# Building the expert gates of a PEER layer in steps beside the products, with one-hot rows made four tokens at a time and a third activations buffer

### Which function is being tuned?

```python
def peer(x, w_pq, sub_k1, sub_k2, u_emb, v_emb):
    q = (xt @ w_pq).reshape(T, PEER_HEADS, 2, PEER_HALF)
    s1 = jnp.einsum('thd,hkd->thk', q[:, :, 0], sub_k1)
    s2 = jnp.einsum('thd,hkd->thk', q[:, :, 1], sub_k2)
    v1, i1 = lax.top_k(s1, PEER_TOPK)
    v2, i2 = lax.top_k(s2, PEER_TOPK)
    cand = (v1[..., :, None] + v2[..., None, :])
    cidx = (i1[..., :, None] * N_KEYS + i2[..., None, :])
    sc, sel = lax.top_k(cand, PEER_TOPK)          # over the 256 pairs
    eidx = jnp.take_along_axis(cidx, sel, axis=-1)
    gates = jax.nn.softmax(sc, axis=-1)
    # per token t and chosen expert e:
    act = jax.nn.gelu(einsum('cd,ced->ce', xc, u_emb[ic]))
    return einsum('ce,ced->cd', gc * act, v_emb[ic])
```

### Which lines change?

G is built over the 48 steps of u0, u1 and u2 by a table instead of by generators that run at two steps per product. Step s is the product s mod 16 of u(s div 16). The routing of block 1 is spread over steps 1 to 20; the one-hot rows of block 0 (32 quads of four tokens) go into steps 7 to 22, two quads each, those of block 1 into steps 27 to 34, four quads each. A one-hot row for one token was one VectorE instruction with a compare and a multiply (128 x 128); now one instruction compares four tokens (128 x 512) and a second multiplies by the gates. The looking up takes one compare of 128 x 2048 per index where it took eight of 128 x 256, and its multiply moves to GpSimd. A third activations buffer lets u2 run before G is stored; u0 is gated beside products 7, 9, 11 and 13 of u2. `hid_e_lo` gives way to low halves that are written over the activations.

```diff
+ROUTE_AT = {1: 1, 4: 1, 5: 2, **{s: 1 + (s % 3 == 2) for s in range(6, 21)}}
+MARKS_AT = {0: ((0, 0), (0, 1)), 21: ((1, 0),), 22: ((1, 1),)}
+SUMS_AT, TURN_AT = {2: (0, 0), 3: (0, 1), 23: (1, 0), 24: (1, 1)}, {4: 0, 25: 1}
+QUADS, QUADS_AT = S // 4, {}
+for _i in range(16):
+    QUADS_AT[7 + _i] = range(2 * _i, 2 * _i + 2)
+for _i in range(8):
+    QUADS_AT[27 + _i] = range(QUADS // 2 + 4 * _i, QUADS // 2 + 4 * _i + 4)
+GATE_AT = {0: (7, 9, 11, 13), **{p: (0, 4, 8, 12) for p in range(1, PARTS)}}
...
-        acts = [at(f"acts{i}", PH0 + (32 + 16 * i) * KB, [P, PT, S]) for i in range(2)]
+        ACTS_AT = [PH0 + 32 * KB, PH0 + 48 * KB, PH0 + 16 * KB]
+        acts = [at(f"acts{i}", a, [P, PT, S]) for i, a in enumerate(ACTS_AT)]
+        hid_e = at("hid_e", PH0, [P, PT, S], F32R)
+        hid_of = [[h_hi if i == PARTS - 2 else hid_e, at(f"hid_lo{i}", ACTS_AT[i % 3], [P, PT, S], F32R)] for i in range(PARTS)]
...
# VectorE, before: a token at a time
-                            e.tensor_scalar(hot1[h][:], row("iota"), by_choice[:, 0, t:t + 1], by_choice[:, 2, t:t + 1],
-                                            ALU.is_equal, ALU.mult).then_inc(hot1_in, 1)
-                            if b == 1 and t % 2:
-                                e.tensor_scalar(hot2[h][:], row("iota"), by_choice[:, 1, t:t + 1], None, ALU.is_equal
-                                                ).then_inc(hot2_dve, 1)
# VectorE, after
+            def mark_places(b, i):
+                if (b, i) == (1, 1):
+                    e.wait_ge(hot_mm, QUADS // 2)
+                e.wait_ge(dve_step, own.n)
+                e.tensor_tensor(eq[b][i][:], half_u[i][:].unsqueeze(3).broadcast_to([P, PH, TOPK, TOPK]),
+                                row("iota")[:, 0:TOPK].unsqueeze(1).unsqueeze(1).broadcast_to([P, PH, TOPK, TOPK]), ALU.is_equal
+                                ).then_inc(marked, 1)
...
+            def hot_rows(hot, k, q):
+                return e.tensor_tensor(hot[:], row("iota").unsqueeze(1).broadcast_to([P, 4, N_KEYS]),
+                                       by_choice[:, k, 4 * q:4 * q + 4].unsqueeze(2).broadcast_to([P, 4, N_KEYS]), ALU.is_equal)
...
+            def build_g():
+                units = route_1()
+                for step in range(3 * PT):
+                    if step in SUMS_AT:
+                        sum_of_choices(*SUMS_AT[step])
+                    for _ in range(ROUTE_AT.get(step, 0)):
+                        next(units)
+                    if step == 21:
+                        below_best(1)
+                    for b, i in MARKS_AT.get(step, ()):
+                        mark_places(b, i)
+                    for q in QUADS_AT.get(step + 1, ()):
+                        e.wait_ge(turn_in, q // (QUADS // 2) + 1)
+                        if hot_freed(q) > 0:
+                            e.wait_ge(hot_mm, hot_freed(q))
+                        hot_rows(hots(q)[0], 0, q).then_inc(hot1_in, 1)
+                        if hot2_ready(q)[0] is hot2_dve:
+                            hot_rows(hots(q)[1], 1, q).then_inc(hot2_dve, 1)
+                    for q in QUADS_AT.get(step + 1, ()):
+                        e.wait_ge(hot1_in, q + 1)
+                        e.tensor_tensor(hots(q)[0][:], hots(q)[0][:],
+                                        by_choice[:, 2, 4 * q:4 * q + 4].unsqueeze(2).broadcast_to([P, 4, N_KEYS]), ALU.mult
+                                        ).then_inc(hot1_gated, 1)
                     yield
...
             def u_products(p, gated):
-                if gated is not None:
-                    gate(gated, 0)
-                    gate_rest(gated, 0)
                 for n in range(PT):
+                    if gated is not None and n in GATE_AT[gated]:
+                        gate(gated, GATE_AT[gated].index(n))
+                        gate_rest(gated, GATE_AT[gated].index(n))
                     ahead(f"u{p}", n)
...
# ScalarE
-                    if p >= 2 and n % 4 == 0:
-                        e.wait_ge(hid_lo_in, 4 * (p - 2) + n // 4 + 1)
...
# GpSimd
+            def numbers(b):
+                for i in range(2):
+                    e.wait_ge(marked, 2 * b + i + 1)
+                    e.tensor_tensor(eq[b][i][:], eq[b][i][:], val[:, b, i::2, :].unsqueeze(2).broadcast_to([P, PH, TOPK, TOPK]),
+                                    ALU.mult).then_inc(pick_mul, 1)
+
             for b in range(NB):
+                numbers(b)
                 e.wait_ge(turn_in, b + 1)
...
# SyncE: the stores, then the load of g_part and of a gain, beside u2
+            def store_beside(step):
+                for _ in range(STORE_AT.get(step, 0)):
+                    store_g(stored[0])
+                    stored[0] += 1
+                if STORE_AT.get(step, 0) and stored[0] == S // PT:
+                    for s in range(2):
+                        e.wait_ge(g_out[s], 16 * (S // PT // 2))
+                    load_g(0)
+                    e.wait_ge(hot_mm, QUADS)
+                    load_gain("g_mix_2")
```

More of the change, by code:

```diff
@@ L191, in pair_tiles @@
     return m // 2 % 2, (n, n + 1)
-STORE_AT = {12 + 2 * i: 1 for i in range(8)} | {27 + i: 1 for i in range(5)}
+ROUTE_AT = {1: 1, 4: 1, 5: 2, **{s: 1 + (s % 3 == 2) for s in range(6, 21)}}
[6 more added lines that the diff above has]
+    QUADS_AT[27 + _i] = range(QUADS // 2 + 4 * _i, QUADS // 2 + 4 * _i + 4)
+STORE_AT = {}
+for _s, _qs in QUADS_AT.items():
+    for _q in _qs:
+        if _q % 4 == 3:
+            STORE_AT[_s + 1] = STORE_AT.get(_s + 1, 0) + 1
+GATE_AT = {0: (7, 9, 11, 13), **{p: (0, 4, 8, 12) for p in range(1, PARTS)}}
 class Side:
@@ L272, in build @@
         best_in, pick_exp, picked_in, turn_mm, turn_in = sem("best_in"), sem("pick_exp"), sem("picked_in"), sem("turn_mm"), sem("turn_in")
-        hot1_in, hot2_pool, hot2_dve, hot_mm, stage_in = sem("hot1_in"), sem("hot2_pool"), sem("hot2_dve"), sem("hot_mm"), sem("stage_in")
+        marked, pick_mul = sem("marked"), sem("pick_mul")
+        hot1_in, hot1_gated, hot2_pool, hot2_dve, hot_mm, stage_in = (sem(n) for n in (
+            "hot1_in", "hot1_gated", "hot2_pool", "hot2_dve", "hot_mm", "stage_in"))
         u_sum, u_act, gate_mul, hid_hi_in, hid_lo_in, gf_mul, y_sq = sem("u_sum"), sem("u_act"), sem("gate_mul"), sem("hid_hi_in"), sem("hid_lo_in"), sem("gf_mul"), sem("y_sq")
@@ L367, in build @@
         cand = at("cand", o + 4 * KB, [P, TOPK, TOPK])
-        eq = at("eq", PH0 + 56 * KB, [P, PH, TOPK, TOPK])
+        eq = [[at(f"eq{b}{i}", PH0 + k * KB, [P, PH, TOPK, TOPK]) for i, k in enumerate(ks)] for b, ks in enumerate(((48, 56), (8, 0)))]
         best = at("best", o + 6 * KB, [P, NB, PH, TOPK])
@@ L371, in build, with hots, hot_freed, hot2_ready @@
         half_u = [at(f"half_u{i}", o + (8 - 3 * i) * KB, [P, PH, TOPK], U32) for i in range(2)]
[L372 to L376, removed]
+        picked = at("picked", PH0 + 16 * KB, [P, NB, 3, NE])
+        by_choice = at("by_choice", PH0 + 29 * KB, [P, 3, S])
+        hot1 = [[at(f"hot1_{b}{i}", PH0 + 2 * i * KB, [P, 4, N_KEYS]) for i in range(n)] for b, n in enumerate((4, 8))]
+        hot2 = [[at(f"hot2_{b}{i}", SCR + (16 + 2 * i) * KB if i < 4 else PH0 + (13 + 2 * i) * KB, [P, 4, N_KEYS]) for i in range(n)]
+                for b, n in enumerate((4, 8))]
+        N_HOT = (4, 8)
+        def hots(q):
+            b = q // (QUADS // 2)
+            return hot1[b][q % N_HOT[b]], hot2[b][q % N_HOT[b]]
+        def hot_freed(q):
+            b = q // (QUADS // 2)
+            return max(q - N_HOT[b] + 1, b * (QUADS // 2))
+        def hot2_ready(q):
+            if q < QUADS // 2:
+                return hot2_pool, q + 1
+            k, j = (q - QUADS // 2) // 4, q % 4
+            return (hot2_pool, QUADS // 2 + 2 * k + j + 1) if j < 2 else (hot2_dve, 2 * k + j - 1)
         stage = [at(f"g_stage{i}", SCR + 8 * KB * i, [P, PARTS, PT, PT]) for i in range(2)]
[L378 to L381, removed]
+        gf_row = at("gf_row", PH0 + 16 * KB, [P, D])
+        junk = [at(f"junk{i}", PH0 + 24 * KB + 2 * KB * i, [P, BANK]) for i in range(2)]
         PA = PH0
@@ L731, in tensor_program @@
             score_half(2 * PH - 1)
[L734 to L747, removed]
+            def build_g():
+                for step in range(3 * PT):
+                    if step in TURN_AT:
+                        b = TURN_AT[step]
+                        open_bank(4, (turn_in, b + 1))
+                        e.wait_ge(picked_in, b + 1)
+                        turn(4, [picked[:, b, k, :] for k in range(3)]).then_inc(turn_mm, 1)
+                    for q in QUADS_AT.get(step, ()):
+                        open_bank(side_bank(q), (stage_in, q + 1))
+                        e.wait_ge(hot1_gated, q + 1)
+                        e.wait_ge(*hot2_ready(q))
+                        first, second = hots(q)
@@ L748, in build_g @@
                         for k in range(4):
-                            h = (t4 + k) % N_HOT
```

(132 more changed lines are left out.)

38 lines of the change are left out of this document (6 added, 32 removed).

### What did one profiled run look like?

How to read it: one execution, slowest core, us unless ns; L and a number is a source line. 1 busy time by engine, 2 the same in 40 slices (tenths; PEclk the granted TensorE clock), 3 DMA queues, 4 the chain that set the end, 5 groups by cost and what they waited for, 6 DMA issues and landing times.

```text
span 3384.2 us, 42004 instructions
## 1 busy us (share of the span) xinstructions
PE 3301.6 (98%) x17540; PEld 2822.7 (83%) x17540; DVE 2078.3 (61%) x2551; ACT 1518.6 (45%) x1745; POOL 193.6 (6%) x240
## 2 busy tenths in 40 slices
PE   8989998989999999999999999999999999999999
PEld 7878997878888888888888887788898888888887
DVE  7865799965555546464566656456665555545554
ACT  6754443434343434343443454445444444434442
POOL 1000006730000000000000001000000000000000
PEclk9999999999999999999999999999999999999999
DMA  5434445655555555646566554433545455555554
GB/s 210 161 118 169 161 163 162 212 210 205 194 212 186 198 213 186 223 175 224 187 221 227 186 190 175 159 135 131 196 167 198 174 187 187 196 190 186 186 188 173
DMA packets 101933, 628.03 MB, mean 186 GB/s; under 512 B 9712, under 2 KB 26736, under 8 KB 29296
## 3 DMA queue, kind: packets, MB, share of 16 engines
q1 hardware_dynamic: 101744, 625.34, 51.7%
HBM read 606.43 MB, written 18.87 MB: 185 GB/s over the span
## 4 chain that ended last, share of the span: by engine, by line
PE 91%; DVE 4%; ACT 2%; issue 2%; DMA 1%; POOL 0%; SPq 0%; DVEq 0%; ACTq 0%
PE bank L530 29%; PE bank L531 15%; PE bank L471 14%; PE bank L472 14%; PE bank L473 14%; PE bank L538 1%; PE bank L750 1%; DVE w_lo L1610 1%; ACT w_hi L995 1%; PE bank L641 1%; DVE hot L2063 1%; PE bank L592 0%; POOL small L2423 0%; PE bank L890 0%; PE bank L889 0%
## 5 line engine op out<-in xcount | busy, mean ns | idle before, releaser
L1610 DVE TENSOR_TENSOR w_lo<-w_raw,w_hi 128x2048 fp32r<-128x2048 f32 (+1 forms) x552 | 1263.0, 2288 | 920.0 <-ACT w_hi L995 919.8
L530 PE MATMUL bank<-h,w_hi 128*128 128x512 f32 x4224 | 1502.2, 400 | 13.6 <-DVE w_lo L1610 11.3
L995 ACT ACTIVATE w_hi<-w_raw 128x2048 fp32r<-128x2048 f32 (+1 forms) x552 | 1053.8, 1909 | 673.2 <-PE bank L473 513.7
L531 PE MATMUL bank<-h,w_lo 128*128 128x256 f32 x4224 | 1187.3, 281 | 0.0
L530 PEld LDWEIGHTS bank<-h,w_hi 128*128 128x128 f32 x4224 | 796.4, 189 | 208.8 <-issue 10.4
L531 PEld LDWEIGHTS bank<-h,w_lo 128*128 128x128 f32 x4224 | 800.6, 190 | 0.5
L471 PE MATMUL bank<-w_hi,hid_e_hi 128*128 128x512 f32 x896 | 348.9, 389 | 0.0
L472 PE MATMUL bank<-w_lo,hid_e_hi 128*128 128x512 f32 x896 | 348.6, 389 | 0.0
L473 PE MATMUL bank<-w_hi,hid_e_lo 128*128 128x512 f32 x896 | 348.6, 389 | 0.0
L471 PEld LDWEIGHTS bank<-w_hi,hid_e_hi 128*128 128x128 f32 x896 | 168.2, 188 | 35.0
L473 PEld LDWEIGHTS bank<-w_hi,hid_e_lo 128*128 128x128 f32 x896 | 168.2, 188 | 34.9
(11 more groups left out here) (315 smaller groups left out, 3435.3 us busy)
## 6 DMA issues: line engine op xcount, KB each, us to landing
w_raw<-in_u_cols SPq DMA_DIRECT2D x128, 1024.0 KB, 4.8
w_raw<-in_v_rows SPq DMA_DIRECT2D x128, 1024.0 KB, 4.8
w_raw<-in_w_gu SPq DMA_DIRECT2D x88, 1024.0 KB, 4.8
w_raw<-in_w_down SPq DMA_DIRECT2D x44, 1024.0 KB, 4.8
w_raw<-in_w_gate SPq DMA_DIRECT2D x40, 1024.0 KB, 4.8
w_raw<-in_w_dil SPq DMA_DIRECT2D x24, 1024.0 KB, 4.9
w_raw<-in_w_out SPq DMA_DIRECT2D x16, 1024.0 KB, 4.8
w_raw<-in_w_pq SPq DMA_DIRECT2D x16, 1024.0 KB, 4.8
```

The source lines that it names most:

```text
L530: e.matmul(psum[g.bank[n]][:], hi[:, cut:cut + P], both, start=t == 0, stop=False)
L531: last = e.matmul(psum[g.bank[n]][:, 0:S], lo[:, cut:cut + P], a[:, t, 0, :], start=False, stop=t == g.tiles - 1)
L995: e.activation(w_hi[i % N_SPLIT][:, 0:n], w_raw[i % N_RAW][:, 0:n], ACT.Copy).then_inc(w_hi_in, 1)
L1610: e.tensor_tensor(w_lo[s][:, 0:n], w_raw[i % N_RAW][:, 0:n], w_hi[s][:, 0:n].bitcast(F32), ALU.subtract).then_inc(w_lo_in, 1)
```

### How fast was the old version?

| | |
|---|---|
| time, median of 3 runs | 3383.51 us (3382.53 to 3383.83) |
| the profiled execution: its time, its span | 3385.98 us, 3384.2 us |
| TensorE, VectorE, ScalarE, GpSimd busy | 98%, 61%, 45%, 6% |
| mean granted TensorE clock | 0.991 |
| shares of the chain that ended last | TensorE 91%, VectorE 4%, ScalarE 2%, DMA 1% |
| first products of u0 | from about 451.6 us |
| last matrix of G copied to its stage | 725.9 us |
| first product of u2 | 745.65 us |
| TensorE busy (and granted clock), 500 to 560, 560 to 620, 620 to 680, 680 to 740, 740 to 800, 800 to 860 us | 50.7 (0.94), 54.7 (1.00), 57.9 (1.00), 49.3 (0.99), 54.3 (0.92), 60.0 us (1.00) |
| VectorE busy in the same stretches | 57.8, 58.7, 51.3, 39.8, 36.9, 31.6 us |

### What did the forecast say?

VectorE was taken to set the pace where the change acts. To product 7 of u2: 783 us before; after, 727 of TensorE work plus about 10 and 5, 742. Gain 41 us, so 3342 us, between 3327 and 3364.

### Did it help?

About level: a run takes 0.14% less time than it did.

| | before | after |
|---|---|---|
| time, median of 20 runs each | 3382.88 us (3379.34 to 3386.56) | 3377.93 us (3373.43 to 3382.51) |
| ratio | | 0.9986, 95% interval 0.998 to 0.9993 |
| VectorE, GpSimd busy over the span | 2078.3, 193.6 us | 2086.8, 276.8 us |

The change makes the kernel 5 us faster, where 41 us were forecast and 3327 to 3364 us was the range. The profiled execution after took 3373.43 us, with a span of 3371.6 us; it is the shortest of its 20 runs, and the profiled one before (3385.98 us) is longer than most of the runs before. In the profiles PE is TensorE, DVE VectorE, ACT ScalarE and POOL GpSimd.

What follows compares the result with a forecast made beforehand.

Steps and rivals of the forecast that it cites:

- What sets the pace: Beside u0 and u1 of the old kernel, VectorE sets the pace: one group of gate matmuls every 9.3 us.
- TensorE's own work: In G's steps, a u product of 16 tiles takes about 5.3 us and eight tokens' gate products 2.15 us.
- The gap in the old kernel: Before u2, G is stored and g_part takes 7.66 us, so u2 starts only at 745.65 us.
- the prediction's prices: TensorE's work after the change: 39 products at 5.3 us and 32 groups of eight tokens at 2.15 us.
- the allowance: Up to product 7 of u2: about 10 us for VectorE's excess and hand-overs, 5 for SyncE's stores and loads.
- the step that failed: VectorE's four-token rows: compare and multiply cost 1.25 us a quad against 1.18 before, saving little by themselves.
- the strongest way to the other side: Broadcast operands or GpSimd's multiplies slow VectorE's 512-element instructions to 1.2 us, adding 80 us: 3392 us; chance of slower 0.04.
- The multiplies moved to GpSimd: In the looking up, moving the multiplies off VectorE saves it 12 us of about 20 us saved elsewhere.

### Why was the prediction wrong: it priced VectorE's and GpSimd's work as if the two ran apart?

The prediction had the direction and missed the size: it expected 41 us less and a time of 3342 us; the kernel took 3377.93 us, 5 us less than before (ratio 0.9986, 0.998 to 0.9993). From the reading of the first product of u0 to that of product 7 of u2, it forecast 331 us before and 290 us after; the profiled executions show 324.0 and 320.1. The missing 37 us are 7 in the old kernel and 30 in the new one.

**What sets the pace.** The prediction held that VectorE paces the old kernel beside u0 and u1. In block 0's part that was right: VectorE was busy for 57.8 and 58.7 of 60 us from 500 to 620 us. In block 1's part it was half right: from 660 to 720 us VectorE was busy for 51 of 60 us, and the chain of waits from 660 to 725 us is 48% VectorE's rows and 43% TensorE's matmuls, which worked in part by turns, 10.6 us a step. In the new kernel the rows still cost time: with them left almost wholly out it ran 23 us shorter, at 3352.19 us.

**TensorE's own work.** The prediction priced each of 39 products at 5.3 us and each of 32 groups of eight tokens at 2.15 us, 276 us in all. Measured at the best spacing, a product takes 5.65 us and eight tokens 1.69 us, 274 us. Two errors cancelled: a count of matmul records in a window of 10 us made the products too short (30 records, where 16 in 5.65 us are 28.3), and the length of a group of overlapping matmuls made the gate products too long. The spacing of successive readings does without either.

**The gap in the old kernel.** The prediction let u2 begin at 745.65 us. It had begun at 724.98 us: two of its products ran while G was being stored and loaded, and only the third started at 745.65. TensorE's matmuls of the product line by window, before (count in brackets; a product has 16):

```profile
720.00:740.00 20.00, 11.43 (x32) 6.02 (x32) 0.98 0.72 262
740.00:760.00 20.00, 14.29 (x36) 7.58 (x36) 0.77 0.48 175
```

So the old kernel reached product 7 of u2 about 7 us sooner than was counted, and there was that much less to win. The granted clock was 0.77 of 2.4 GHz on average in the 20 us that hold the end of this wait of 9.1 us, and 1.00 in the 60 us behind them: a part of the old gap was paid in clock.

**Where the new kernel's 30 us lie.** From reading to reading, in us; the second column is TensorE's work alone at the prediction's prices:

| steps | forecast, TensorE alone | after | three edits together |
|---|---|---|---|
| 0 to 6 | 31.8 | 42.7 | 44.3 |
| 6 to 22 (block 0's rows) | 117.1 | 125.8 | 119.7 |
| 22 to 26 (looking up for block 1) | 23.4 | 32.7 | 28.7 |
| 26 to 34 (block 1's rows) | 72.5 | 78.8 | 69.6 |
| 34 to 39 (stores and loads) | 30.8 | 40.0 | 31.8 |
| sum | 275.5 | 320.1 | 294.1 |

The prediction allowed 15 us above TensorE's work, for all that VectorE, the hand-overs, the stores and the loads might add; 44.6 us were measured. The three edits are: VectorE's rows a token at a time, the multiplies of the looking up back on VectorE, and SyncE's wait for the stores, its load of G and the gating two products later. They took away 26.0 us; the 18.6 us that stay are near the allowance, and 12.5 of them lie in steps 0 to 6.

**What the four-token rows cost (the step that failed).** The prediction gave a compare and a multiply of 128x512 1.25 us against 1.18 us for four rows of one token, and put down nothing for what they do to GpSimd's rows. With VectorE's rows alone put back to one token an instruction, the kernel took 3360.55 us (0.9947 of before, 0.9931 to 0.9964), 13 us less by the medians and 14.7 us less in the stages above. This is the main cause of the small gain, and it has two parts. In block 0's steps VectorE is never idle, and the second pass itself costs: two quads (eight tokens) take 2.50 us, as forecast, but eight rows of one token take 2.15 us, 0.35 us less in each of 16 steps, 5.6 us; the stage fell by 5.9 us. In block 1's steps the price falls on GpSimd: beside a stream of 128x512 forms its 128x128 row went from a mean of 0.73 us before to 1.34 us. At eight rows a step this is 10.7 us, where TensorE needs 9.0; GpSimd's rows then carried 75 us of the chain of waits. With VectorE's rows put back, that stage fell by 9.1 us. With the four-token form kept and GpSimd's rows left out but for the first quads, the kernel took 3368.34 us (0.9954, 0.9937 to 0.997), 11 us less by the medians and 9.0 us by the stages, 7.1 of them in block 1's. The mechanism was named as the strongest way to the other side; it was expected there as 1.2 us for each VectorE instruction, while the averages were 0.72 and 0.75 us, and most of its price fell on GpSimd.

**The multiplies moved to GpSimd.** They were counted as 12 us that VectorE saves. Block 1's two took 4.6 and 4.9 us on GpSimd and stopped VectorE for nearly all of it: `w_lo` took 6.71 us beside one, and 2.28 us without. Block 0's two stretched two `w_lo` to 4.64 and 4.19 us. That is some 13 us of VectorE's time for all four, and done on VectorE they take 2.28 us each, 9.1 us. With the four put back, the kernel took 3373.55 us (0.998, 0.997 to 0.9989), so moving them away saved nothing. The Trainium skill, "SBUF — State Buffer", section "Who interferes with whom", says that a VectorE instruction with two inputs in SBUF contends with a GpSimd instruction that reads SBUF, and calls the shared port pair behind it an exclusive lock. This case's trace agrees, with 6.71 = 2.28 + 4.43 us. The undisturbed multiply's length also agrees with the Trainium skill: "GPSIMD Engine Reference", section "Elementwise — side-by-side cycle accounting", has 4497 ns for a tensor_tensor add of 2048 float32 elements. The shortest multiply of that size took 4.63 us here.

**The allowances.** Ten us were set aside for VectorE's excess and hand-overs. The first six steps alone used them up: 42.7 us against 31.8, with VectorE idle for only 1.5 us and TensorE waiting 4.0 us for the choices ahead of their turning; none of the edits shortened this stage. The looking up for block 1 (steps 22 to 26) took another 9.3 us more than was put down for TensorE's work there, 3.9 of which went when its multiplies were put back on VectorE. Five us were set aside for SyncE's stores and loads; products 34 to 39 took 40.0 us against 30.8. SyncE sits in order behind the store of G (8.76 us) and cannot send the next chunk. With its wait and load, and the gating that needs them, moved two products on, the stage took 32.3 us and the kernel 3370.56 us (0.9973, 0.9963 to 0.9983).

**What follows for the schedule.** The new order of steps and the third buffer were sound when taken together; what each is worth was not measured. With rows of one token, the multiplies on VectorE and the later load, the kernel took 3348.85 us (0.9902, 0.9885 to 0.9918), 33 us less than before. That is inside the forecast range: of the forecast 41 us, 33 were there to be had, and three parts of the change gave 28 of them back. By the stage times the three are worth 14.7, 5.3 and 7.5 us alone and 26.0 together. The split of the first, some 5.6 us for VectorE's second pass and 9.0 us for the hold-up, rests on single profiled executions.

### What carries over to other kernels?

Before work moves between VectorE and GpSimd, or a VectorE form with one tensor operand becomes one with two, look at what GpSimd does at that moment, and add its time to VectorE's instead of laying it beside it. Merging four instructions into one helps only by their fixed cost; here eight rows with a compare and a multiply in one pass over 128 elements (2.15 us) were cheaper than two passes over 512 elements for the same eight tokens (2.50 us), and held the other engine up less. An in-order queue that both stores results and loads weights should reach a wait on a store only when that store is long done, and a first instruction after a wait in a trace is not the first of its stage: count the instructions before it.

### What did the hardware show?

GpSimd and VectorE stopped each other for whole instructions, not in shares: VectorE took 6.71 us for a `w_lo` of 2.28 beside a multiply of 4.63, and 5.61 us for two compares of 1.29 together; GpSimd took up to 8.79 us for a multiply that took 4.63 at the shortest. VectorE's one-token rows (one tensor and two values per partition) were gentler in one direction: with them GpSimd's row kept its mean (0.80 us, 0.79 before the change), and beside the 128x512 forms it took 1.09. In the other direction they were stopped too. Beside a GpSimd multiply, VectorE in the kernel with rows a token at a time:

```profile
619.30 6.34 DVE L2066 TENSOR_SCALAR hot<-rows,by_choice 128x128 f32<-128x128 f32 x8
```

Eight such rows take about 2.2 us elsewhere (2.22 at 520.45 us); here they took 6.34, 4 us more, while a multiply of 4.55 us ran. Why the one form costs GpSimd so little and is still stopped by its multiply, the runs do not tell. Even GpSimd instructions of one element a partition lasted 0.65 us on average beside the 128x512 forms and 0.35 us without them.
